# Reordering the side steps between the chunks of a gated delta rule: turn of keys and values, state step, query taps

## The diff under test

Only the order of steps changes, with the waits that this order needs; every matmul and every vector operation stays.

- The first chunk's turn of keys and values (`kv_turn`, 8 transposes on TensorE) goes from gap 7 to gap 11, and VectorE's reading of it (`v_kv`) from gap 8 to gap 13.
- In chunks 1 to 3 VectorE's state step (`v_r`) goes from gap 4 or 5 to gap 8, behind level 1.
- The query's three remaining taps (`v_qtaps`, 12 operations in one step in gap 9 of chunk 1) become three steps of four operations in gaps 9, 11 and 13. What follows from them (tanh, silu, squares, sums) moves to gaps 14 to 17.
- The reading of those sums becomes a step of its own (`v_qread`, gap 17 of chunk 1, new signal `qsr_ok`), which the turn of the forgetting attention's query (gap 16 to 18) waits for; the reciprocal square root (`v_rq`) goes from gap 14 of chunk 1 to gap 6 of chunk 2. In chunk 2 `k_state` waits for that query's copy, since both use bank `fb[2]`.

```diff
--- before.py
+++ after.py
@@ -170,7 +170,7 @@
     "vn_mm": "new values", "vn_ok": "their copy", "ds_mm": "state update", "st_ok": "state",
     "qt_mm": "q turned", "qact_ok": "first tap of q, its tanh, squares of 2 silu(q)",
     "qcv_ok": "fourth", "qs_ok": "2 silu(q)", "qss_mm": "their sums",
-    "rq_ok": "1 / |q|",
+    "qsr_ok": "those sums read out", "rq_ok": "1 / |q|",
     "fvt_mm": "it turned", "fvt_ok": "its copy",
     "fqt_mm": "turned", "fqt_ok": "scaled copy",
     "fcr_ok": "forget tile of a head, then with the tiles before", "s_mm": "scores of a head", "msk_ok": "masked",
@@ -721,6 +721,8 @@
                     mm.then_inc(sig["kq_mm"], 1)
 
             def k_state(c):
+                if c == 2:
+                    pe.wait_ge(sig["fqt_ok"], 1)
                 if c == 3:
                     pe.wait_ge(sig["fx_ok"], 2)
                 for h in range(H):
@@ -825,7 +827,7 @@
             def fq_turn(c):
                 copied(pe, G_FQ)
                 r_ready(c)
-                pe.wait_ge(sig["rq_ok"], 1)
+                pe.wait_ge(sig["qsr_ok"], 1)
                 turn_tiled(fb[2], fq_tok, sig["fqt_mm"])
 
             def scores(h):
@@ -887,7 +889,7 @@
                 steps.setdefault((c, g), []).append(step)
 
             for c in range(NT):
-                for g, step in ((0, rows), (3, kk), ((7, 3, 5, 3)[c], kv_turn)):
+                for g, step in ((0, rows), (3, kk)) if c == 0 else ((0, rows), (3, kk), ((3, 5, 3)[c - 1], kv_turn)):
                     put(c, g, step)
                 if c:
                     put(c, 3, k_state)
@@ -896,11 +898,12 @@
                     put(c, 5 + 2 * lev, lev_xz(lev))
                 put(c, 18, v_new)
                 put(c, 19, new_state)
+            put(0, 11, kv_turn)
             put(1, 8, q_turn)
-            put(1, 13, q_sums)
+            put(1, 17, q_sums)
             for h, g in enumerate((8, 13, 17, 23)):
                 put(1 + g // GAPS, g % GAPS, fv_turn(h))
-            put(1, 16, fq_turn)
+            put(1, 18, fq_turn)
             for c in (2, 3):
                 h = 2 * (c - 2)
                 for g, step in ((7, scores(h)), (10, scores(h + 1)), (12, p_turn(h)), (14, p_v(h)), (15, p_turn(h + 1)),
@@ -1259,9 +1262,9 @@
                 put(1 + (g + 1) // GAPS, (g + 1) % GAPS, a_fvt(h))
             put(0, 4, a_b)
             put(1, 9, a_qtap)
-            put(1, 11, a_qtanh)
-            put(1, 12, a_qsq)
-            put(1, 17, a_fqt)
+            put(1, 14, a_qtanh)
+            put(1, 16, a_qsq)
+            put(1, 19, a_fqt)
             put(2, 10, a_ztanh)
             put(2, 15, a_gate(0))
             put(3, 10, a_zt)
@@ -1671,23 +1674,30 @@
                                                   in1=gb[0][:, h * P:(h + 1) * P], op0=ALU.mult, op1=ALU.add)
                 mm.then_inc(sig["st_ok"], 1)
 
-            def v_qtaps(c):
-                dve.wait_ge(sig["qact_ok"], 1)
-                for j in (2, 1, 0):
+            def v_qtap(j):
+                def go(c):
+                    if j == 2:
+                        dve.wait_ge(sig["qact_ok"], 1)
+                    else:
+                        dve.wait_ge(sig["qcv_ok"], 2 - j)
                     for h in range(H):
                         mm = add_tap(qc[:, h, :], fb[0][:, h * P:(h + 1) * P], prm_col("conv_qkv", 4 * h + j), 3 - j)
                     mm.then_inc(sig["qcv_ok"], 1)
-                    dve.wait_ge(sig["qcv_ok"], 3 - j)
+                return go
 
             def v_qsilu(c):
                 dve.wait_ge(sig["qact_ok"], 2)
                 dve.scalar_tensor_tensor(out=qc[:, :, :], in0=at[:, :, :], scalar=1.0, in1=qc[:, :, :], op0=ALU.add, op1=ALU.mult)\
                     .then_inc(sig["qs_ok"], 1)
 
+            def v_qread(c):
+
+                dve.wait_ge(sig["qss_mm"], 1)
+                dve.tensor_scalar(qst[:, 0, :], fb[2][:, 0:H], 4.0 * EPS, None, ALU.add).then_inc(sig["qsr_ok"], 1)
+
             def v_rq(c):
 
-                dve.wait_ge(sig["qss_mm"], 1)
-                link(dve.tensor_scalar(qst[:, 0, :], fb[2][:, 0:H], 4.0 * EPS, None, ALU.add))
+                dve.wait_ge(sig["qsr_ok"], 1)
                 rsqrt(qst[:, 1, :], qst[:, 0, :], qst[:, 2, :])
                 dve.tensor_scalar(qst[:, 1, :], qst[:, 1, :], HD ** -0.5, None, ALU.mult).then_inc(sig["rq_ok"], 1)
 
@@ -1762,16 +1772,21 @@
             split_steps(put, lambda p, hf: lambda c: (lo_second if hf else lo_first)(p))
             for c in range(NT):
                 late = 5 if c == 2 else 3
-                for g, step in ((0, v_rows), (3, v_kk), (late, v_kv), (max(late, 4), v_r)) if c else ((8, v_kv),):
+                for g, step in ((0, v_rows), (3, v_kk), (late, v_kv)) if c else ():
                     put(c, g, step)
                 for lev in range(1, NLEV):
                     put(c, 5 + 2 * lev, v_lev(lev))
             for h in range(H):
                 put((4 * h + 8) // GAPS, (4 * h + 8) % GAPS, v_unit(G_FK, h, fk[:, h, :]))
                 put(1 + (5 * h + 5) // GAPS, (5 * h + 5) % GAPS, v_unit(G_FV, h, fv[:, :]))
-            put(1, 9, v_qtaps)
-            put(1, 11, v_qsilu)
-            put(1, 14, v_rq)
+            put(0, 13, v_kv)
+            for c in range(1, NT):
+                put(c, 8, v_r)
+            for j in (2, 1, 0):
+                put(1, 13 - 2 * j, v_qtap(j))
+            put(1, 15, v_qsilu)
+            put(1, 17, v_qread)
+            put(2, 6, v_rq)
             put(2, 5, v_ch)
             put(2, 11, v_zs)
             put(3, 1, v_sctaps)
```

## The program it belongs to

```python
q, k, v = split(silu(causal_dwconv(qkv_a, conv_qkv)))      # 4 taps each
qa, ka = l2norm(q), l2norm(k)
# per chunk and head:
L  = strict_lower(kb @ k.T * decay)
Tm = inverse(eye + L)                 # triangular solve
u, w = Tm @ vb, Tm @ (kb * exp(gc))
attn = (q @ k.T) * decay
# from chunk to chunk:
v_new = u - w @ S
o     = (q * exp(g)) @ S + attn @ v_new
S     = S * exp(g_last) + (k * exp(g_last - g)).T @ v_new
```

## Where the time went without the edit

| | us |
|---|---|
| median of 3 executions | 385.44 (384.81 to 388.42) |
| profiled execution, its time | 388.6 |
| its span on the slowest core (core 5) | 386.8 |
| spans of the eight cores | 379.5 to 386.8 |
| TensorE matmul busy | 365.5 (94% of the span) |
| VectorE busy | 193.7 (50%) |
| ScalarE busy | 90.6 (23%) |
| GpSimd busy | 52.0 (13%) |

### One profiled run, no edit

One profiled execution on the slowest core, in us unless ns is written; L12 is line 12 of the kernel. 1 busy time (PEld: TensorE's weight loads), 2 busy tenths in 40 slices (PEclk: granted clock), 3 DMA queues, 4 the chain that ended last, 5 costly groups with the idle time before them and its releaser, 6 DMA issues.

```text
span 386.8 us, 9286 instructions; the slowest of 8 cores (379.5 to 386.8 us)
## 1 busy us (share of the span) xinstructions
PE 365.5 (94%) x4075; PEld 244.3 (63%) x4075; DVE 193.7 (50%) x470; ACT 90.6 (23%) x211; POOL 52.0 (13%) x68
## 2 busy tenths in 40 slices
PE   4999999998899987999999999999979999999992
PEld 1787777876788876875677766774764444446330
DVE  2748669888654966257451864224311324444302
ACT  3824254332222232210232122320001111011100
POOL 2000001502450314003550222000000000000000
PEclk9699999999999996999999999999999999999998
DMA  7999994818030303039635699639998999999401
GB/s 224 317 341 340 335 344 152 300 32 310 2 108 3 108 0 108 3 123 310 221 125 208 211 322 339 221 110 297 313 335 292 332 338 334 349 342 340 178 0 27
DMA packets 12888, 84.07 MB, mean 217 GB/s; under 512 B 1456, under 2 KB 1968, under 8 KB 3376
## 3 DMA queue, kind: packets, MB, share of 16 engines
q1 hardware_dynamic: 12848, 83.48, 64.5%
HBM read 83.21 MB, written 0.26 MB: 216 GB/s over the span
## 4 chain that ended last, share of the span: by engine, by line
PE 87%; DVE 7%; DMA 2%; issue 2%; ACT 1%; SPq 0%; DVEq 0%; ACTq 0%
PE acc L1041 10%; PE acc L512 8%; PE acc L483 6%; PE acc L484 5%; PE acc L485 5%; PE fb L1062 5%; PE gb L1045 5%; PE acc L515 4%; PE gb L512 3%; PE gb L738 3%; PE gb L755 3%; PE acc L523 2%; PE acc L557 2%; DMA ring<-wstream_in 2%; PE gb L515 2%
## 5 line engine op out<-in xcount | busy, mean ns | idle before, releaser
L483 PE MATMUL acc<-xg_h,w_h 128*128 128x512 f32 x112 | 48.0, 429 | 0.0
L484 PE MATMUL acc<-xg_l,w_h 128*128 128x512 f32 x112 | 44.4, 396 | 0.0
L485 PE MATMUL acc<-xg_h,w_l 128*128 128x512 f32 x112 | 44.3, 396 | 0.0
L1384 POOL TENSOR_TENSOR olev<-lt,msk 128x256 f32<-128x256 f32 x24 | 21.3, 892 | 119.8 <-DVE lt L1606 70.1
L512 PE MATMUL acc<-ring,xw 128*32 128x256 f32 x448 | 35.2, 386 | 0.0
L1078 ACT CAST w_h<-ring 128x512 fp32r<-128x512 f32 x32 | 19.4, 617 | 51.8 <-PE acc L485 42.7
L1041 PE MATMUL acc<-ring,r 128*32 128x512 f32 x208 | 29.5, 600 | 0.0
L1659 DVE TENSOR_TENSOR xt<-xt,gb 128x256 f32<-128x256 f32 x24 | 10.0, 418 | 33.2 <-PE gb L755 33.2
L485 PEld LDWEIGHTS acc<-xg_h,w_l 128*128 128x128 f32 x112 | 21.4, 192 | 4.9
L483 PEld LDWEIGHTS acc<-xg_h,w_h 128*128 128x128 f32 x112 | 21.6, 193 | 4.2 <-issue 1.0
L484 PEld LDWEIGHTS acc<-xg_l,w_h 128*128 128x128 f32 x112 | 21.6, 193 | 3.2
(11 more groups left out here) (399 smaller groups left out, 711.7 us busy)
## 6 DMA issues: line engine op xcount, KB each, us to landing
ring<-wstream_in SPq DMA_DIRECT2D x55, 1024.0 KB, 9.7
ring_k<-wstream_in SPq DMA_DIRECT2D x6, 1024.0 KB, 11.1
ring_wh<-wstream_in SPq DMA_DIRECT2D x5, 1024.0 KB, 10.0
ring_wl<-wstream_in SPq DMA_DIRECT2D x4, 1024.0 KB, 11.6
ring_rows<-wstream_in SPq DMA_DIRECT2D x4, 1024.0 KB, 9.7
x_in<-xT_in SPq DMA_DIRECT2D x4, 512.0 KB, 8.7
ring<-wstream_in SPq DMA_DIRECT2D x2, 512.0 KB, 9.2
msk<-masks_in SPq DMA_DIRECT2D x1, 832.0 KB, 21.7
```

The lines of the kernel that those rows point to most:

```text
L483: pe.matmul(o, wh, xh, start=start, stop=False)
L484: pe.matmul(o, wh, xl, start=False, stop=False)
L485: return pe.matmul(o, wl, xh, start=False, stop=stop)
L1384: pool.tensor_tensor(olev[lev % 2][:, :, :], lt[:, :, :], tiles(msk[:, M_LEV + lev, :], 2), ALU.mult)\
```

## Measured

New time over old: 0.9876, so faster.

| | before | after |
|---|---|---|
| median, us | 385.63 (4 executions) | 382.24 (380.57 to 382.70, 4 executions) |
| ratio after / before | | 0.9876 (0.9837 to 0.9914) |
| slowest core's span in the profiled execution, us | 386.8 (core 5) | 380.6 (core 0) |
| spans of the eight cores, us | 379.5 to 386.8 | 377.0 to 380.6 |

A forecast was written before the change was run, and what follows sets the result against it. TensorE was taken to bound the kernel where the change acts; shorter waits (0.6, 0.5 and 2.1, together 3.2 us) plus regained clock gave 4.7 to 6 us, so 380.3 us, range 377.5 to 383.5.

The forecast's parts named there:

- The waits in chunk 1: TensorE's waits for VectorE in chunk 1: moving the state step gains 0.5 us, splitting the query's taps 2.1 us.
- The wait in chunk 0: TensorE's waits in chunk 0: the 1.40 us one hardly pays, the 1.19 us one goes; gain about 0.6 us.
- The clock after the change: TensorE's clock on core 5 behind chunk 1's 2.45 us wait: without that wait, expected to stay at 2.4 GHz.
- The clock in chunk 1: Low clock right after chunk 1's 2.45 us wait: about 3.2 us back on core 5, 1.5 us on core 4.
- The core that sets the end: End of the kernel: core 4, nearly as slow as core 5, gains 1.5 us from the clock and then sets it.
- The counter-case: Chunk 2, level 1: about 2.8 us of VectorE operations ahead make new waits, clock falls for 7 us: 387 us.

## Afterwards

### Why the prediction held in its range, and where its sum was off

The main cause of the gain is the query's taps: as one step of 3.38 us on VectorE they delayed level 3 of chunk 1, TensorE waited 2.45 us for it, and behind that wait its clock fell to the 1.2 GHz level on six of eight cores. With the taps spread over three levels and nothing else changed, chunk 1 took 38.5 to 39.1 us on every core instead of 41.0 (full clock), 42.5 or 44.1 (clock fallen), and the kernel's time was 0.9866 of the one before (0.9779 to 0.9954), against 0.9876 (0.9837 to 0.9914) for the whole change, 385.6 to 382.2 us.

The forecast was 380.3 us, 5.1 us of gain; 3.4 were measured. It took what it expected of cores 4 and 5 in the profiled execution, whose time of 388.4 us was the highest of four, off the median. Point by point:

- **The waits in chunk 1** were forecast to shrink by 0.5 us (state step behind level 1) and 2.1 us (taps). The state step alone took the wait from 1.11 to 0.65 us and the chunk from 41.0 to 40.5. The taps alone took 1.9 to 2.5 us from the chunk where the clock was full. Together chunk 1 went from 41.0 to 38.0 to 38.7 us, 2.3 to 3.0 us. This holds.
- **The wait in chunk 0** was forecast to gain 0.6 us: the 1.40 us wait hardly pays, because ScalarE's copy of the level comes late anyway, and the 1.19 us wait goes. At full clock chunk 0 went from 42.4 to 41.7 us. As waits and lengths this holds.
- **The clock after the change** was forecast to stay at full speed once the longest wait was gone, and a fall in chunk 0 was put at nothing. This is the step that failed. The forecast priced the new wait in chunk 0 and not what it does: before, TensorE idled 1.40 us and then did the transposes for 0.9 us while ScalarE finished its copy; after, it idles 2.07 us for that copy. Behind it the clock fell on all eight cores in the first profile of the changed kernel (core 5: 0.62, then 0.53 in the stretches from 95.5 to 99.5 us), so chunk 0 took 43.1 us and not 41.7. That is 1.4 us on every core in that profile. It would be most of the missing 1.7 if the other three executions were alike, which no trace shows. With chunk 0's part undone, no core's clock fell there; with eight needless transposes put into the wait, idle time 1.19 us, none fell either, and chunk 0 took 41.7 to 41.8 us on all cores.
- **The clock in chunk 1** was forecast to be given back, 3.2 us on core 5 and 1.5 us on core 4. Chunk 1 had taken 44.1 us on core 5, 42.5 on core 4 and 41.0 on the cores without a fall: 3.1 and 1.5 us. No core fell there after the change. This holds.
- **The core that sets the end** was forecast to be core 4. It was core 0, at 380.6 us. There the clock fell once more in the stage behind the chunks, behind a wait of 1.89 us:

```profile
282.32 0.17 PE L940 MATMUL gb<-cst,res 128*128 128x8 f32 x1 [1.89 <-issue]
```

That stage took 47.3 us from the branches (line 557) to the first turn of the MLP (line 1011), while it took 43.7 to 45.0 on the other seven. Before, cores 4 and 5 had such a fall there, each behind a wait of 2.16 us (48.1 and 47.1 us), and set the end; core 3 waited 1.95 us there without one. The change does not touch that stage. Who sets the end was thus decided by falls that the forecast left as they were, and that is luck either way: core 4's span went from 386.0 to 377.5 us, and 3.9 of these 8.5 us are this stage (48.1 to 44.2).

- **The counter-case**, the reciprocal square root's chain ahead of level 1 of chunk 2, did not come about. VectorE's timeline of core 5 after the change:

```profile
175.90 0.16 DVE L1454 SCALAR_TENSOR_TENSOR qst<-qst 128x4 f32<-128x4 f32 x1
176.09 0.17 DVE L1702 TENSOR_SCALAR qst<-qst 128x4 f32<-128x4 f32 x1
176.17 0.41 DVE L1662 TENSOR_TENSOR xt<-xt,gb 128x256 f32<-128x256 f32 x1
```

Level 1 follows the chain with no idle time between, where before VectorE had idled 1.38 us ahead of it on this core; but TensorE had projection work to do meanwhile and shows no wait there. Chunk 2 took 44.6 us before (45.4 on core 5) and 44.6 on all eight cores after.

A fall of the clock behind such a wait differs from core to core and from run to run. Over the profiles of the kernels that have the 2.07 us wait, the clock fell behind it on 8, 3 and 3 of 8 cores; behind the 2.45 us wait, on 6, 2 and 6 of 8. Behind the waits of 1.40 us and less in chunks 0 and 1 it fell in none of the eight profiles. It is not all chance: of the 24 cores with the 2.07 us wait, the 12 that had been at full clock in the stage ahead of chunk 0 all fell, and of the 12 that had been granted 0.81 there, for 9 to 15 us and some 45 to 65 us earlier, only two did. So the run with the eight transposes, in which six cores had been at 0.81 before, rests mostly on its other two cores, neither of which fell. The Trainium skill, "TensorE: Matmul & The Clock Gate", section "What's actually happening", says that the window in which TensorE's activity is watched is free-running and does not start anew with a kernel. The traces fit that and do not show it: the same kernel with the same 2.07 us wait gave 43.1 us on eight cores once and on three cores another time, and 41.7 on the rest. The same section of the Trainium skill names two states of the clock, 1.2 and 2.4 GHz. Core 5's matmuls of 512 columns start 0.43 us apart in the one and 0.23 us apart in the other; but the later executions also show them 0.26 us apart, at a granted clock of 0.81 in stretches of up to 25 us.

What stays open: the median of the whole change cannot be told from those of its parts by these intervals (0.9866 for the taps alone, 0.9878 with chunk 0's part undone and 0.9879 for the whole change measured again overlap widely), so the 1.4 us of chunk 0 is shown in the chunks' lengths and not in the whole time. It is not shown either what it is in a wait that makes the clock fall, its length in one piece or the idle share around it, nor why earlier stretches at 0.81 go with fewer falls.

### What to carry to other kernels

A long step of side work on an in-order engine that also serves a serial chain should be cut into pieces no longer than the slack of one link; here 3.38 us in one piece made a 2.45 us wait, and three pieces of 1.1 us left one of at most 0.63. When work is moved out of a wait, ask what the engine now does there: 0.9 us of matmuls moved out of a wait let it grow from 1.40 to 2.07 us, and where the clock fell behind it, that took back twice what the move had gained. Where a wait of TensorE cannot be shortened, work that fits inside it, even needless, may keep the clock up at no cost, as eight transposes did here.

### What the runs showed of the hardware that was not expected

- Waits that differ little had very different consequences. Behind 1.40 us and less: no fall. Behind 2.07 us: a fall on 14 of 24 cores, each costing 1.4 us in chunk 0. Behind 2.45 us: a fall on 14 of 24 cores, costing 1.2 to 3.1 us in chunk 1. In the stage behind the chunks, in the first two profiles: a fall behind 1.89 and twice behind 2.16 us, none behind 1.95 us or behind the waits of 0.9 to 1.7 us on eleven other cores.
- Whether the 2.07 us wait made the clock fall went with what the core had been granted long before: 12 of 12 cores that had been at full clock ahead of chunk 0 fell, and 2 of 12 that had been at 0.81 there for 9 to 15 us.
- A fall could come late: on core 1 of the kernel with chunk 0's part alone TensorE had resumed at 96.48 us, its matmuls of 512 columns still took 0.40 us at 97.31, and 0.63 us at 97.84.
